# Transformer layer on one core: shared slots, smaller first loads and multiplied zeros at the start of the projection

**Profiler page.** One profiled execution on the slowest core, in us unless ns is written; L12 is line 12 of the kernel. 1 busy time (PEld: TensorE's weight loads), 2 busy tenths in 40 slices (PEclk: granted clock), 3 DMA queues, 4 the chain that ended last, 5 costly groups with the idle time before them and its releaser, 6 DMA issues.

```text
span 881.7 us, 11271 instructions
## 1 busy us (share of the span) xinstructions
PE 850.4 (96%) x4152; PEld 527.5 (60%) x4152; DVE 362.4 (41%) x609; ACT 278.8 (32%) x420; POOL 45.6 (5%) x46
## 2 busy tenths in 40 slices
PE   5999999999999999999999999999999999999993
PEld 4788888888888888886435344353543535434331
DVE  6454664666466457655202131221313223132126
ACT  6564554554554455452004111011110111101104
POOL 1101130012002001000000000000000000000002
PEclk9999999999999999999999999999999999999997
DMA  9985657457545577858799999999999999999993
GB/s 334 385 277 188 193 167 260 143 164 236 171 143 191 191 291 268 333 167 321 287 422 379 390 422 420 417 420 419 422 422 418 422 422 418 421 422 421 421 417 134
DMA packets 67792, 281.28 MB, mean 319 GB/s; under 512 B 4752, under 2 KB 4912, under 8 KB 45104
## 3 DMA queue, kind: packets, MB, share of 16 engines
q1 hardware_dynamic: 66544, 276.63, 80.9%
q0 software_dynamic: 1216, 4.24, 1.6%
HBM read 278.70 MB, written 2.14 MB: 319 GB/s over the span
## 4 chain that ended last, share of the span: by engine, by line
PE 86%; DMA 7%; SPq 3%; DVE 2%; issue 1%; ACT 1%; DVEq 0%; ACTq 0%
PE bank L1529 22%; PE bank L1208 13%; PE bank L1210 13%; PE bank L1209 13%; PE bank L1561 10%; PE bank L1493 6%; DMA extra<-in_w_up 3%; DMA ring<-in_w_down 3%; SPq L430 2%; PE bank L1458 2%; PE bank L1459 1%; PE bank L1258 1%; SPq L437 1%; PE bank L1290 1%; PE bank L1267 1%
## 5 line engine op out<-in xcount | busy, mean ns | idle before, releaser
L801 DVE TENSOR_TENSOR w_lo<-ring,w_hi 128x1024 fp32r<-128x1024 f32 x128 | 164.1, 1286 | 118.6 <-ACT w_hi L527 118.2
L527 ACT ACTIVATE w_hi<-ring 128x1024 fp32r<-128x1024 f32 x128 | 133.7, 1057 | 117.9 <-PE bank L1210 108.5
L1208 PE MATMUL bank<-w_hi,hT_hi 128*128 128x512 f32 x384 | 153.6, 400 | 5.5 <-DVE w_lo L801 5.5
L1210 PE MATMUL bank<-w_hi,hT_lo 128*128 128x512 f32 x384 | 150.8, 393 | 0.0
L1209 PE MATMUL bank<-w_lo,hT_hi 128*128 128x512 f32 x384 | 150.4, 392 | 0.0
L1529 PE MATMUL bank<-ring,xeT 128*64 128x512 f32 x384 | 115.4, 597 | 1.3 <-DMA extra<-in_w_up 0.7
L1529 PE MATMUL bank<-early_a,xeT 128*64 128x512 f32 x256 | 86.9, 597 | 0.3 <-DMA early_a<-in_w_up 0.3
L1208 PEld LDWEIGHTS bank<-w_hi,hT_hi 128*128 128x128 f32 x384 | 72.8, 190 | 21.5 <-issue 7.2
L1529 PE MATMUL bank<-extra,xeT 128*64 128x512 f32 x248 | 83.7, 598 | 1.2 <-DMA extra<-in_w_up 0.7
L1210 PEld LDWEIGHTS bank<-w_hi,hT_lo 128*128 128x128 f32 x384 | 72.6, 189 | 15.7
L1209 PEld LDWEIGHTS bank<-w_lo,hT_hi 128*128 128x128 f32 x384 | 72.9, 190 | 14.6
(11 more groups left out here) (201 smaller groups left out, 935.2 us busy)
## 6 DMA issues: line engine op xcount, KB each, us to landing
ring<-in_w_in SPq DMA_DIRECT2D x47, 1024.0 KB, 5.2
ring<-in_w_gate SPq DMA_DIRECT2D x24, 1024.0 KB, 18.9
ring<-in_w_up SPq DMA_DIRECT2D x24, 1024.0 KB, 20.5
extra<-in_w_up SPq DMA_DIRECT2D x19, 1024.0 KB, 18.9
early_a<-in_w_gate SPq DMA_DIRECT2D x17, 1024.0 KB, 14.8
ring<-in_w_out SPq DMA_DIRECT2D x16, 1024.0 KB, 5.2
early_a<-in_w_up SPq DMA_DIRECT2D x15, 1024.0 KB, 22.5
ring<-in_w_down SPq DMA_DIRECT2D x15, 1024.0 KB, 22.4
```

The source lines that it names most:

```text
L527: nc.scalar.activation(w_hi[:, n % SPLITS, :], ring[:, at, cols], ACT.Copy).then_inc(halves_hi, 1)
L801: ins = nc.vector.tensor_tensor(w_lo[:, n % SPLITS, :], ring[:, at, cols], w_hi[:, n % SPLITS, :].bitcast(F32), ALU.subtract)
L1208: nc.tensor.matmul(dst, hi, rhs_of(rhs[0]), start=first, stop=False)
L1210: return nc.tensor.matmul(dst, lo, rhs_of(rhs[0]), start=False, stop=last)
```

**Timings so far.**

| what | before |
|---|---|
| time, median of 3 | 882.28 us |
| the profiled execution's own time | 883.53 us |
| its span in the trace | 881.7 us |
| TensorE busy (matmul) | 850.4 us, 96% of the span |
| VectorE, ScalarE, GpSimd busy | 362.4, 278.8, 45.6 us |
| DMA moved | 281.28 MB, mean 319 GB/s |
| TensorE's first projection matmul | starts at 10.40 us |
| TensorE's waits in the first 110 us | 3.5 us (table part), 5.5 us (first w_lo), no others |

**Computes.**

```python
h = rmsnorm(x, attn_norm_g[l])
proj = h @ w_in[l]                     # (256 x 2048) @ (2048 x 6152)
fox_qkv = proj[..., :3 * FOX_WIDTH]
moba_qkv = proj[..., 3 * FOX_WIDTH:3 * MIX_WIDTH]
...
fq, fk, fv = [to_heads(t, N_FOX_HEADS) for t in jnp.split(fox_qkv, 3, axis=-1)]
mq, mk, mv = [to_heads(t, N_MOBA_HEADS) for t in jnp.split(moba_qkv, 3, axis=-1)]
```

**Modification.**

- The load of the table's first part (gains, relT, one-hot: 224 KB) is cut in two: gains (24 KB) first; relT and one-hot (200 KB) after all of xT and the first six slots.
- xT comes in parts of 2, 2, 4, 4 and 4 row blocks instead of 4 x 4, and the first half slot in two blocks with a semaphore each.
- In the first head group slots 0 to 7 hold 2 row blocks of queries and the same 2 of keys each; the products alternate between the banks of queries and keys. Values stay in slots 8 to 11. The conversion of the activations goes along with the slots, and the steps that turn queries and keys by head move to slots 8 to 11.
- TensorE multiplies zeros three times at the start; the band's matmul moves from the start to after slot 1, its copy to VectorE's step of slot 2.
- The load of x and the second large table part are issued ahead of slot 6, and the sum of squares is a slot later.

```diff
+WARM_UPS = 3
+SHARED = 2 * KD // KPS
...
-FIRST_COLS = COLS["onehot"].stop
+GAIN_COLS, FIRST_COLS = COLS["gT"].stop, COLS["onehot"].stop
+XT_PARTS = ((0, 2), (2, 4), (4, 8), (8, 12), (12, 16))
...
-            sp.dma_start(small[:, 0:FIRST_COLS], small_in[:, 0:FIRST_COLS]).then_inc(first_loaded, 16)
+            sp.dma_start(small[:, 0:GAIN_COLS], small_in[:, 0:GAIN_COLS]).then_inc(gains_loaded, 16)
...
+            def shared_load(s):
+
+                if s >= RING:
+                    sp.wait_ge(halves_split, 2 * (s - RING + 1))
+                j, k = divmod(2 * s, KPS)
+                for b, landed in enumerate((queries_in[s], slot_in[s % RING])):
+                    sp.dma_start(ring[:, s % RING, b * HALF_SLOT:(b + 1) * HALF_SLOT].rearrange("p (k n) -> p k n", k=2),
+                                 w_in_v[:, j, k:k + 2, b * 1024:b * 1024 + 512]).then_inc(landed, 16)
 
             xT_load(0)
-            for part, landed in enumerate((first_half_in, slot_in[0])):
-                sp.dma_start(ring[:, 0, part * HALF_SLOT:(part + 1) * HALF_SLOT].rearrange("p (k n) -> p k n", k=2),
-                             w_in_v[:, 0, 2 * part:2 * part + 2, 0:512]).then_inc(landed, 16)
+            for k in range(2):
+                sp.dma_start(ring[:, 0, k * 512:(k + 1) * 512], w_in_v[:, 0, k, 0:512]).then_inc(first_block_in[k], 16)
+            sp.dma_start(ring[:, 0, HALF_SLOT:].rearrange("p (k n) -> p k n", k=2),
+                         w_in_v[:, 0, 0:2, 1024:1536]).then_inc(slot_in[0], 16)
             xT_load(1)
-            qkv_load(0, 1, True)
+            shared_load(1)
             xT_load(2)
+            shared_load(2)
+            shared_load(3)
             xT_load(3)
-            qkv_load(0, 2, True)
+            shared_load(4)
+            shared_load(5)
+            xT_load(4)
+            sp.dma_start(small[:, GAIN_COLS:FIRST_COLS], small_in[:, GAIN_COLS:FIRST_COLS]).then_inc(first_loaded, 16)
             sp.dma_start(small[:, FIRST_COLS:], small_in[:, FIRST_COLS:]).then_inc(small_loaded, 16)
...
@@ TensorE
-            pe.wait_ge(first_loaded, 16)
-            nc.tensor.matmul(bank[7][0:HEADS, 0:384], of("relT", BUCKETS + 1), of("onehot", BUCKETS + 1), start=True,
-                             stop=True).then_inc(small_pe, 1)
+            pe.wait_ge(sq_added, 1)
+            for _ in range(WARM_UPS):
+                nc.tensor.matmul(bank[6][:, :], sqs[:, 0, 0:P], sqs[:, :, :].rearrange("p o t -> p (o t)"), start=True,
+                                 stop=True)
...
+                    if attending or s >= SHARED:
+                        half_product(h, 2 * s + part, (hT_hi, hT_lo), 2 * b, KPS * j + 2 * part, 0, KD - 1)
+                    elif s + part == 0:
+                        first_half()
+                    else:
+                        pe.wait_ge(hT_ready, 2 * s + 2)
+                        half_product(h, 2 * s + part, (hT_hi, hT_lo), 2 * part, 2 * s, 0, KD - 1)
...
             for s in range(SLOTS_QKV):
-                if s == 0:
-                    pe.wait_ge(small_dve, 1)
                 period(0, s, False)
+                if s == 1:
+                    pe.wait_ge(first_loaded, 16)
+                    nc.tensor.matmul(bank[7][0:HEADS, 0:384], of("relT", BUCKETS + 1), of("onehot", BUCKETS + 1),
+                                     start=True, stop=True).then_inc(small_pe, 1)
```

More of the change, by code:

```diff
@@ L261, in layer @@
         bank = [ctx.enter_context(nc.psum_tensor(f"bank{i}", [P, 512], F32)) for i in range(8)]
-        xT_in_s = [sem(f"xT_loaded{c}") for c in range(4)]
+        xT_in_s = [sem(f"xT_loaded{c}") for c in range(len(XT_PARTS))]
+        gains_loaded = sem("gains_loaded")
+        first_block_in = [sem(f"first_block_in{k}") for k in range(2)]
+        queries_in = [sem(f"queries_in{s}") for s in range(SHARED)]
+        blocks_hi, blocks_split = sem("blocks_hi"), sem("blocks_split")
         x_loaded, gfin_loaded = sem("x_loaded"), sem("gfin_loaded")
-        first_half_in = sem("first_half_in")
         parts_ready = sem("parts_ready")
@@ L391, in qkv_load @@
                              w_in_v[:, j, :, bass.ds(col, 512)]).then_inc(slot_in[s % RING], 16)
-            sp.dma_start(small[:, 0:FIRST_COLS], small_in[:, 0:FIRST_COLS]).then_inc(first_loaded, 16)
+            sp.dma_start(small[:, 0:GAIN_COLS], small_in[:, 0:GAIN_COLS]).then_inc(gains_loaded, 16)
             def xT_load(c):
-                sp.dma_start(xT[:, 4 * c:4 * c + 4, :], xT_in[:, 4 * c:4 * c + 4, :]).then_inc(xT_in_s[c], 16)
+                ks = slice(*XT_PARTS[c])
+                sp.dma_start(xT[:, ks, :], xT_in[:, ks, :]).then_inc(xT_in_s[c], 16)
@@ L406, in _ @@
             sp.dma_start(small[:, FIRST_COLS:], small_in[:, FIRST_COLS:]).then_inc(small_loaded, 16)
-            for s in range(3, SLOTS_QKV):
+            for h in range(HALF):
+                sp.dma_start(x_blocks[:, 1 + h::2, :], x_in[0, h * P:(h + 1) * P, :].rearrange(
+                    "p (c n) -> p c n", n=512)).then_inc(x_loaded, 16)
+            for s in range(RING, SHARED):
+                shared_load(s)
+            for s in range(SHARED, SLOTS_QKV):
                 qkv_load(0, s, True)
[L409 to L412, removed]
@@ L520, in high @@
                 done = 2 * SLOTS_QKV * h + n
-                if isinstance(h, int) and done == 0:
-                    act.wait_ge(first_half_in, 16)
+                if isinstance(h, int) and h == 0 and s < SHARED and n % 2 == 0:
+                    act.wait_ge(queries_in[s], 16)
                 else:
@@ L530, in _, with high_block, high_hT @@
             nc.scalar.activation(sd[:, :], lf[:, 0, FOX:FOX + 2], ACT.Copy)
[L531 to L534, removed]
+            def high_block(k):
+                act.wait_ge(first_block_in[k], 16)
+                cols = slice(k * 512, (k + 1) * 512)
+                ins = nc.scalar.activation(w_hi[:, 0, cols], ring[:, 0, cols], ACT.Copy)
+                ins.then_inc(blocks_hi, 1)
+            act.wait_ge(gains_loaded, 16)
+            def high_hT(k):
+                for c, (k0, _) in enumerate(XT_PARTS):
+                    if k == k0:
+                        act.wait_ge(xT_in_s[c], 16)
                 nc.scalar.activation(hT_hi[:, k, :], xT[:, k, :], ACT.Copy,
                                      scale=gT[:, k:k + 1]).then_inc(hT_hi_ready, 1)
-                if k in (1, 3, 6, 7):
-                    high(0, (1, 3, 6, 7).index(k))
+            for k in range(2):
+                high_hT(k)
+                high_block(k)
+            high(0, 1)
+            for k in range(2, 4):
+                high_hT(k)
+            for n in range(2, 4):
+                high(0, n)
             def attend(h, s):
@@ L573, in to_tokens @@
             def to_tokens(h, b):
-                act.wait_ge(halves_used, 2 * SLOTS_QKV * h + 8 * (b + 1))
+                done = 2 * SHARED if isinstance(h, int) else 2 * SLOTS_QKV * h + 8 * (b + 1)
+                act.wait_ge(halves_used, done)
                 if not (isinstance(h, int) and 2 * h + b == 0):
@@ L582, in period @@
             def period(h, s, attending):
-                if s in (4, 8):
-                    to_tokens(h, s // 4 - 1)
+                if s in ((4, 8) if attending else (8, 9)):
+                    to_tokens(h, (s // 4 - 1) if attending else s - 8)
+                if not attending and s + 2 < SHARED:
+                    for k in (2 * s + 4, 2 * s + 5):
+                        high_hT(k)
                 high(h, 2 * s + 4)
@@ L597, in _ @@
             for s in range(SLOTS_QKV):
-                if s == 4:
+                if s == 5:
                     act.wait_ge(x_loaded, 16 * HALF)
@@ L719, in _ @@
             nc.gpsimd.memset(sqs[:, :, :], 0.0).then_inc(sq_added, 1)
-            pool.wait_ge(first_loaded, 16)
+            pool.wait_ge(gains_loaded, 16)
             pool.wait_ge(small_loaded, 16)
@@ L799, in low @@
                 done = 2 * SLOTS_QKV * h + n
-                dve.wait_ge(halves_hi, done + 1)
+                dve.wait_ge(halves_hi, done)
                 ins = nc.vector.tensor_tensor(w_lo[:, n % SPLITS, :], ring[:, at, cols],
@@ L803, in low, with low_block, low_hT @@
                 ins.then_inc(halves_split, 1)
-            dve.wait_ge(small_pe, 1)
-            nc.vector.tensor_copy(band, bank[7][0:HEADS, 0:384]).then_inc(small_dve, 1)
-            for k in range(KD):
+            def low_block(k):
+                dve.wait_ge(blocks_hi, k + 1)
+                cols = slice(k * 512, (k + 1) * 512)
+                nc.vector.tensor_tensor(w_lo[:, 0, cols], ring[:, 0, cols], w_hi[:, 0, cols].bitcast(F32),
+                                        ALU.subtract).then_inc((blocks_split, halves_split)[k], 1)
+            def low_hT(k):
                 dve.wait_ge(hT_hi_ready, k + 1)
@@ L811, in _ @@
                                                op1=ALU.subtract).then_inc(hT_ready, 1)
-                if k in (1, 3, 6, 7):
```

(38 more changed lines are left out.)

**Forecast.** TensorE was taken to set the time; the table part's landing at 26.4 us, plus 1.5 for the band matmul and 1.9 for slow matmuls, put the fifth half slot 5.8 us later: 888.1 us, range 884.6 to 890.2.

**After the run.** New time over old: 1.009, so slower.

The changed kernel takes 890.61 us (median of 6 runs, 889.36 to 891.04) against 882.60 us (6 runs, 881.03 to 883.27). The ratio is 1.009, 95% interval 1.0079 to 1.0101: 7.0 to 8.9 us slower. The prediction named the direction and the place, but the time lies 0.4 us above its range.

What follows compares the result with a forecast made beforehand.

Steps and rivals of the forecast that it cites:

- TensorE sets the time here, and a shift at the start reaches the end: From the projection's start TensorE waits for nothing for over 100 us; shifting the fifth half slot, near 23.9 us, moves the end equally.
- The start gains: First four half slots: TensorE starts near 6.2 us, zeros having raised the clock, and finishes them near 18.6, 5.3 us ahead.
- The table part comes too late: Band matmul after slot 1: its table part lands behind 8,416 KB in one queue, at 26.4 us.
- some 8: Wait after slot 1: TensorE idles some 8 us for the table's second part.
- TensorE loses its clock in the wait: After the wait: band matmul costs 1.46 us, and some nine more matmuls at 0.43 instead of 0.23 cost 1.9.
- some nine more: Matmuls after the wait, besides the band matmul: some nine at 0.43 us instead of 0.23, costing 1.9 us.
- the sum: Effective start of the fifth half slot: 26.4 + 1.5 + 1.9 = 29.7 against 23.9, so 5.8 us later.
- about 2.5: Projection start before the change: first matmuls at 0.43 us each, the rest at 0.23, costing about 2.5 us more.
- without the clock loss: Fifth half slot's effective start if TensorE kept its clock: 3.3 us later instead of 5.8.
- What was said to cost nothing: Transposing queries later and sharing slots cost nothing on TensorE's path.

**Why the prediction was right on the cause and short on the size.**

**The main cause of the outcome.** In the changed kernel TensorE stands still for 8.42 us, from 18.57 to 26.99, because the band matmul was put after slot 1 while the 200 KB it reads are issued behind all of xT and six slots. With that load alone moved ahead of slot 2 the kernel took 879.0 us instead of 890.6; with the matmul alone moved to after slot 3 it took 878.8 us. The kernel before took 882.6.

**TensorE sets the time here, and a shift at the start reaches the end.** Right. The shift between the traces before and after was 7.1 us once the first eight half slots were done (34.94 and 42.06), 7.07 at 311 us and at the first expert matmul at 418 us, and 6.8 at the last matmul.

**The start gains.** It was forecast that TensorE starts near 6.2 us instead of 10.40, with its clock up thanks to the zeros, and has four half slots done near 18.6. It started at 6.57 and had them done at 18.57. That the end agrees so closely is in part luck: the start came 0.4 us late, the second half slot began at 9.65 instead of 10.4, and short gaps followed. With the harmful wait gone (the table part loaded ahead of slot 2), the work around 311 us came 4.45 us earlier than before the change; with the zeros left out as well, 2.55 us earlier.

**The table part comes too late.** Forecast: it lands in the order of issue, after 8,416 KB, at 26.4 us. It could be used at 26.99, 0.6 us later. Right in mechanism, short by 0.6 us: the wait was 8.42 us against "some 8".

**TensorE loses its clock in the wait.** Right, and shown by a run: with nine multiplications of zeros put into the wait the part still landed at 26.9 us, but the matmuls after it went at 0.23 us instead of 0.43, and the kernel took 887.9 us instead of 890.6.

**The step that failed is the size of two terms, above all the clock's.** The prediction put "some nine more" slow matmuls behind the band matmul, costing 1.9 us. It does not say where the nine come from; they fit the 5.47 us that TensorE had spent at the slow pace in the kernel before (10.40 to 15.87), less the 1.46 us of the band matmul. But after the wait the granted clock stayed at 0.50 for 6.9 us (26.99 to 33.86), and twelve matmuls and part of a thirteenth were slow: these thirteen cost 2.55 us more than the same thirteen with zeros in the wait. The clock cost 3.26 us in all between these two traces, band matmul included (2.7 between the medians), against 2.6 in the sum. The other term is the landing of the table part, 26.99 instead of 26.4 us.

**The balance.** The sum gave 5.8 us; the shift in the trace is 7.07. At the fast pace a half slot of 12 matmuls takes 2.73 us, 0.2275 each. After the change the fourteenth matmul behind the band matmul started at 34.17 us, so in effect the fifth half slot began at 31.2 (34.17 less 13 x 0.2275) instead of the forecast 29.7. Before the change the fourteenth matmul of all started at 16.16, so the fifth half slot, 48 matmuls in, began at 24.1 (16.16 plus 35 x 0.2275) instead of 23.9. That makes 7.1. Taken apart, the landing adds 0.6 to the forecast. The thirteen matmuls behind the band matmul add 0.9: they took 5.72 us, 2.8 above the fast pace instead of 1.9, and 0.2 of that is their first one, which takes 0.43 us at the full clock too. And 0.2 goes off, because the slow start before the change had cost 2.8 us (10.40 to 16.16 for thirteen matmuls) and not the "about 2.5" that the prediction read. Two of its sums are also rounded by 0.1: 26.4 + 1.5 + 1.9 is 29.8, and without the clock loss its terms give 3.2 and not 3.3.

These sizes alone would have given some 889.4 us, inside the range. The rest up to 890.61 is 0.3 us, by which the median before is higher in six runs (882.60) than in the three that the forecast started from (882.28), and 0.9 us, by which the medians differ more (8.0) than the work in the traces is shifted (7.07). That the time lies 0.4 us above the range therefore hangs on the 0.9. It is not seen as a delay in the traces: the profiled execution of before took 883.53 us, 0.9 above its median, and from the work at 311 us to the last matmul the traces of the six kernels differ by up to 1.3 us, though five of them have the same program there. The 7.07 lies at the low edge of the measured interval (7.0 to 8.9), and whether a part of the 0.9 is real stays open. The range left 2.1 us above the forecast; 1.3 of mis-sized terms, 0.3 and 0.9 together were 2.5.

**What was said to cost nothing.** Turning queries and keys later and mixing them in the slots showed no wait of TensorE in the first 130 us but the one above, and the kernels that keep both but have no long wait (table part loaded earlier, or band matmul later) ran 3.6 and 3.8 us faster than before. What each is worth by itself was not tested.

**What to carry to other kernels.**

When loads are cut and reordered to start sooner, redo the arithmetic for every load that was pushed back: bytes issued ahead of it divided by the pace of landing, against the time at which the in-order engine meets its wait. A small load used by a matmul of no urgency can stop the busiest engine for as long as megabytes take to pass. Either load it a little earlier or use it a little later; both gave the same here (879.0 and 878.8 us), and zeros in the wait save only the clock's share (887.9 instead of 890.6).

**What the hardware showed that was not expected.**

How long TensorE stayed at 1.2 GHz from the first matmul of a busy stretch differed: 5.5 us in the kernel before (10.40 to 15.87), 6.3 us with the table part early and no zeros at the start (6.60 to 12.90), 6.9 us after the wait in the changed kernel (26.99 to 33.86). The three matmuls of zeros, the same instructions at the same 1.39 us, took 5.40 us in the changed kernel, 4.64 with the table part early, 4.40 with the band matmul later and 4.99 with zeros in the wait. The matmuls of the four kernels are the same up to there, so it seems that in some runs the clock rose within these matmuls. The page "TensorE: Matmul & The Clock Gate" of the Trainium skill says in Part 1 that the number of slow matmuls varies between runs of one kernel; these four times agree. A price for a restart is better given as a span of values than as one.

The granted clock of a profile has to be read with the pace beside it. In the kernel before the stretch from 10 to 15 us reads 1.00, though its matmuls go at 0.43 us each (eleven of them from 11.17 to 15.87 us), against 0.23 later (stretch and its length us, busy us of PE, PEld, DVE, ACT, POOL with their instructions, granted clock, DMA share, GB/s):

```profile
10.00:15.00 5.00, 4.59 (x11) 3.70 (x12) 4.00 (x8) 3.67 (x7) 0.00 (x0) 1.00 1.04 403
```
